# Keys chosen for all query tiles at once beside four products, attention by step, output to routing in one stage, end stages with all tiles on chip

**Trace summary.** The page is one execution under the profiler, slowest core; times in us unless marked ns, Lnnn a source line. Parts: engine busy times, 40 slices in busy tenths (PEclk is TensorE's granted clock), DMA queues, the critical chain, the costliest instruction groups (busy, mean ns, idle before and its releaser), DMA issues. The chain is left out here.

```text
span 5307.9 us, 56115 instructions
## 1 busy us (share of the span) xinstructions
PE 4043.9 (76%) x19540; PEld 3161.0 (60%) x19540; DVE 2834.7 (53%) x3457; ACT 1828.9 (34%) x2086; POOL 699.2 (13%) x669
## 2 busy tenths in 40 slices
PE   5799896288868299991999978467756755999940
PEld 0688564288866288771877766334435644877730
DVE  0321377443344788884234423358884434988833
ACT  0211054443332277772132211022222013777730
POOL 0000201132212012121000000011121011211101
PEclk7899998699989599995899999755678966999975
DMA  8421421412123499996122222320003466999943
GB/s 369 146 90 63 153 79 48 147 41 72 52 109 107 150 348 377 378 376 197 60 75 88 78 84 97 116 97 20 9 12 130 138 166 213 394 393 393 370 170 138
DMA packets 482851, 868.24 MB, mean 164 GB/s; under 512 B 58016, under 2 KB 182368, under 8 KB 476520
## 3 DMA queue, kind: packets, MB, share of 16 engines
q1 hardware_dynamic: 443400, 727.02, 39.1%
q0 software_dynamic: 26880, 93.65, 5.0%
q10 hardware_dynamic: 12384, 45.09, 2.2%
HBM read 716.18 MB, written 144.78 MB: 162 GB/s over the span
## 5 line engine op out<-in xcount | busy, mean ns | idle before, releaser
L1880 DVE TENSOR_TENSOR exp_w_rest<-exp_raw,exp_w_top 128x2048 fp32r<-128x2048 f32 x384 | 874.8, 2290 | 200.2 <-ACT exp_w_top L1787 198.3
L1787 ACT CAST exp_w_top<-exp_raw 128x2048 fp32r<-128x2048 f32 x384 | 735.0, 1914 | 339.0 <-DMA exp_raw<-in_moe_w 109.4
L1690 PE MATMUL exp_up<-exp_w_top,exp_xt_top 128*128 128x512 f32 x1024 | 410.8, 401 | 3.9 <-issue 2.9
L1691 PE MATMUL exp_up<-exp_w_rest,exp_xt_top 128*128 128x512 f32 x1024 | 408.9, 399 | 0.0
L1692 PE MATMUL exp_up<-exp_w_top,exp_xt_rest 128*128 128x512 f32 x1024 | 408.3, 399 | 0.0
L3967 PE MATMUL proj_acc<-proj_h_top,proj_w_top 128*128 128x512 f32 x800 | 323.4, 404 | 5.9 <-PE proj_acc L3969 5.9
L3968 PE MATMUL proj_acc<-proj_h_rest,proj_w_top 128*128 128x512 f32 x800 | 312.9, 391 | 0.0
L3969 PE MATMUL proj_acc<-proj_h_top,proj_w_rest 128*128 128x512 f32 x800 | 312.8, 391 | 0.0
L1690 PEld LDWEIGHTS exp_up<-exp_w_top,exp_xt_top 128*128 128x128 f32 x1024 | 194.8, 190 | 51.9 <-issue 4.9
L1692 PEld LDWEIGHTS exp_up<-exp_w_top,exp_xt_rest 128*128 128x128 f32 x1024 | 194.7, 190 | 47.9
L1691 PEld LDWEIGHTS exp_up<-exp_w_rest,exp_xt_top 128*128 128x128 f32 x1024 | 194.7, 190 | 46.7
(11 more groups left out here) (563 smaller groups left out, 9085.1 us busy)
## 6 DMA issues: line engine op xcount, KB each, us to landing
exp_raw<-in_moe_w SPq DMA_DIRECT2D x192, 1024.0 KB, 13.7
exp_raw<-in_w_gate SPq DMA_DIRECT2D x64, 1024.0 KB, 14.3
exp_raw<-in_w_up SPq DMA_DIRECT2D x64, 1024.0 KB, 11.6
exp_raw<-in_w_down SPq DMA_DIRECT2D x64, 1024.0 KB, 12.7
mod_w<-in_w_mod SPq DMA_DIRECT2D x48, 1024.0 KB, 17.6
proj_raw<-in_w_in SPq DMA_DIRECT2D x39, 1024.0 KB, 5.3
exp2x_raw<-in_moe_w SPq DMA_DIRECT2D x18, 1024.0 KB, 9.1
scratch_rows<-exp_y POOLq DMA_DIRECT2D x32, 512.0 KB, 6.6
```

Source lines behind the costliest of these rows:

```text
L1690: pe.matmul(out, l_top, w_top[s][:, cs], start=(kk == 0), stop=False)
L1691: pe.matmul(out, l_top, w_rest[s][:, cs], start=False, stop=False)
L1787: act.copy(w_top[slot(at, u, Q)][:, :], raw[slot(at, u, R)][:, :]).then_inc(top_done, 1)
L1880: dve.tensor_tensor(w_rest[s][:, :], raw[slot(at, u, R)][:, :], w_top[s][:, :].bitcast(F32), ALU.subtract).then_inc(rest_done, 1)
```

**Old kernel.**

| | us |
|---|---|
| median of 3 runs (5309.18 to 5313.65) | 5312.38 |
| the profiled execution | 5309.43 |
| its span in the trace | 5307.9 |
| `fin1`, 2417.5 to 2479.6 | 62.1 |
| `rnn_out`, `kvn`, `uk`, `uv`, 3160.1 to 3446.6 | 156.6, 28.6, 40.9, 60.4 |
| `dsa`, 3446.6 to 4024.7 | 578.1 |
| `att_out`, 4024.7 to 4156.4 | 131.7 |
| `out2`, `norm_moe2`, `route2`, 4156.4 to 4427.0 | 123.0, 41.2, 106.4 |
| `exp2`, 4427.0 to 5054.9 | 627.9 |
| `exp2x`, 5054.9 to 5198.7 | 143.8 |
| `fin2`, 5198.7 to 5307.8 | 109.1 |

**Reference program.**

```python
    score = jnp.einsum('bqh,bqhs->bqs', wib, relu(einsum('bqhd,bsd->bqhs', qib, k_idx))) * IDX_SCALE
    score = jnp.where(causal[None], score, -jnp.inf)
    _, sel = lax.top_k(score, topk)                    # 256 keys for each query
    # attention of 8 heads of 128 over the selected keys, with a slope times the distance
    ...
    y_a = (jax.nn.gelu(gr) * hr) @ w_rnn_out[l]        # rnn_t holds the left side, 1280 wide
    att = dsa_attention(q, rmsnorm(ckv, kv_norm_g[l]), qi, ki, wi, w_uk[l], w_uv[l])
    y_b = att @ w_att_out[l]
    ga, gb = jnp.split(jax.nn.sigmoid(mg), N_BRANCH, axis=-1)
    mix = (ga * y_a + gb * y_b) @ w_out[l]
    h = h + g1[:, None, :] * mix
    u2 = modulate_2(h, norm2_g[l], sh2, sc2)
    h = h + g2[:, None, :] * hier_moe(u2, ...)         # 32 experts in 4 groups, two for each token
    return rmsnorm(h, final_g)
```

**Modification.**

- `gemm_tok`, `norm_transpose`, `kv_norm` and `route_top2` are gone; `pick_and_project` and `project_route` are new; `sparse_attention` and `finish` are rewritten; `experts` is changed where `used` is given. The scratch tensors `c_t` and `h1_t` go and `pick` (1,024 x 1,024) comes.
- `pick_and_project` does the work of `rnn_out`, `kvn`, `uk`, `uv` and all index scores and selections. On TensorE 48 steps (6 tiles x 8 heads) of index scores run first, the last 32 of them each with one of the 32 groups of `uk` and `uv` behind it, then the 16 groups over `rnn_t`. ScalarE splits rows (top), takes the relu, empties the banks, stores `k_t` and `v`, and takes the gate's sigmoid; POOL makes the rest parts, gates, and stores `ya_t`. VectorE norms the latent, adds up the scores, and after step 48 counts for all six tiles in each of 32 rounds, with one small operation of either kind for all six (`taken`, `cand`). Its masks go to `pick`.
- `sparse_attention` loads masks from `pick` and keys and values in four pieces, and runs one flat loop over 64 steps (tile and head): at step i TensorE makes scores of i, turns and multiplies i-2, and transposes outputs in a bank of their own.
- `project_route` makes output product, residual, norm, transpose and logits tile by tile, then the routing. ScalarE and VectorE split factors. VectorE sums the tiles before each tile (`earlier`), and three matmuls give all positions and counts. The 16 scatters stay.
- `finish` loads all eight tiles at once from SP without waits, and POOL issues all 16 gathers up front, with no copies of the indices. The first weighting is done by ScalarE; the norm of a tile is one tile behind; SP stores.
- `experts` with `used`: POOL gathers a block ahead, the last time with a column of zeros as indices.

```diff
--- before.py
+++ after.py
...
-def norm_transpose(nc, name, k, src, g, shift, scale, out_t, out_n=None):
...
-def gemm_tok(nc, name, act_t, w, out, n0=0, residual=None, gain=None):
...
-        ib_all = ph.sb("idx_all", [P, blocks], U32)
+        ib_all = ph.sb("idx_all", [P, blocks + 1], U32)
...
                 if used is not None:
+                    pool.memset(ib_all[:, blocks:blocks + 1], 0)
+                    pool.drain()
+                    gather(0, 0)
+                    pool.wait_ge(xe_in[0], 16)
+
                     def body(b, at, par):
-                        gather(b, par)
+                        gather(b + 1, 1 - par)
                         prepare_store(b, par)
                         store(b, par)
                         end_store(b)
+                        pool.wait_ge(xe_in[1 - par], at[0] * 16 + (16 if par == 0 else 32))
...
+        x = ph.sb("x", [P, NT2, D])
+        m = ph.sb("m", [P, NT2, D])
+        m2 = ph.sb("m2", [P, NT2 if routed else 1, D])
...
-                with sp.Fori(0, NT2 // 2) as i:
-                    for half in range(2):
-                        t = i * 2 + half
-
-                        sp.wait_ge(o_done, t + 1)
-                        sp.dma_start(x[:, half, :], x1[bass.ds(t * P, P), :]).then_inc(x_in[half], 16)
...
+                for t in range(NT2):
+                    tile = slice(t * P, (t + 1) * P)
+                    if not routed:
+                        sp.dma_start(m[:, t, :], acc[tile, :]).then_inc(m_in[t], 16)
+                    sp.dma_start(x[:, t, :], x1[tile, :]).then_inc(x_in[t], 16)
+                for t in range(NT2):
+                    sp.wait_ge(o_done, t + 1)
+                    sp.dma_start(out[t * P:(t + 1) * P, :], x[:, t, :]).then_inc(stored, 16)
+                sp.wait_ge(stored, 16 * NT2)
...
+                if routed:
+                    pool.wait_ge(dest_in, 32)
+                    for t in range(NT2):
+                        pool.indirect_dma_start(out=m[:, t, :], out_offset=None, in_=rows,
+                                                in_offset=bass.IndirectOffsetOnAxis(ap=dst[:, 2 * t:2 * t + 1], axis=0)).then_inc(m_in[t], 16)
+                        pool.indirect_dma_start(out=m2[:, t, :], out_offset=None, in_=rows,
+                                                in_offset=bass.IndirectOffsetOnAxis(ap=dst[:, 2 * t + 1:2 * t + 2], axis=0)).then_inc(m2_in[t], 16)
...
+                def weigh(t):
+                    act.wait_ge(m_in[t], 16)
+                    act.activation(m[:, t, :], m[:, t, :], ACT.Copy, scale=gt[:, 2 * t:2 * t + 1]).then_inc(weighed, 1)
...
+                def add_expert(t):
+                    dve.wait_ge(m2_in[t], 16)
+                    dve.wait_ge(weighed, t + 1)
+                    dve.scalar_tensor_tensor(m[:, t, :], m2[:, t, :], gt[:, 2 * t + 1:2 * t + 2], m[:, t, :], ALU.mult, ALU.add).then_inc(added, 1)
...
+                for t in range(NT2):
+                    if routed:
+                        add_expert(t)
+                    gain_rows(t)
+                    add_rows(t)
+                    if t >= 1:
+                        norm(t - 1)
+                norm(NT2 - 1)
...
-def kv_norm(nc, name, k, c_t, g, out_t):
...
-def sparse_attention(nc, name, k, q_t, k_t, v, qi_t, kw, dist, causal, slopes, att_t):
+def sparse_attention(nc, name, k, q_t, k_t, v, pick, dist, causal, slopes, att_t):
...
+                for i in range(N + 6):
+                    if i < N:
+                        scores(i)
+                    if 2 <= i < N + 2:
+                        turn(i - 2)
+                        values(i - 2)
+                    t = (i - 4) // H - 1
+                    if t >= 0 and (i - 4) % H < 2:
+                        turn_out(t, (i - 4) % H)
...
+                for i in range(N + 6):
+                    if 2 <= i < N + 2:
+                        copies(i - 2)
+                    if i < N:
+                        exp(i)
+                    t = (i - 4) // H - 1
+                    if t >= 0 and (i - 4) % H < 2:
+                        take_out(t, (i - 4) % H)
...
+                for i in range(N + 3):
+                    if 3 <= i:
+                        out(i - 3)
+                    if i < N:
+                        biased(i)
...
-def route_top2(nc, name, k, h_t, w_group, w_expert, b_group, b_expert, tab, tok_of, dest_out, gate_out, extra_out, used_out):
...
+def pick_and_project(nc, name, k, kw, qi_t, causal, dist, pick, c_t, kv_g, w_uk, w_uv, k_t, v, act_t, w, gate_t, out_t):
+    H = IDX_H
+    FIRST = TOPK // P
...
+    XB, OB, AB = 3, 3, 4
+    KV = 4 * NT2
+    LAST = KV + 4 * UNITS
+    SHARED = 2 * (KC - 3 * R)
...
+                for n in range(N):
+                    index_scores(n)
+                    if n >= N - KV:
+                        latent_product(n - (N - KV))
+                for g in range(KV, LAST):
+                    product(g)
...
+                for n in range(N):
+                    relu(n)
+                    if n % 2 == 1 and n // 2 < 3 * R:
+                        top(n // 2)
+                    if n == 15:
+                        top_w(0)
+                    if n >= N - KV + 1:
+                        take(n - (N - KV) - 1)
+                        store_latent(n - (N - KV) - 1)
+                    if n in (20, 26, 32, 38):
+                        top(3 * R + (n - 20) // 6)
+                take(KV - 1)
+                store_latent(KV - 1)
+                for c in range(4, KC):
+                    top(3 * R + c)
+                top_w(1)
+                for q in range(4 * UNITS):
+                    sigmoid(q)
+                    take(KV + q)
...
+                for r in range(32):
+                    bit = 1 << (31 - r)
+                    for t in range(FIRST, NT2):
+                        i = t - FIRST
+                        limit = 0.0 if r == 0 else cand[:, i:i + 1].bitcast(F32)
+                        dve.tensor_scalar((rank if i % 2 == 0 else tied)[:, 0:(t + 1) * P], sel_of(t), limit, None, ALU.is_ge, ALU.add,
+                                          accum_out=count[:, i:i + 1])
+                        if i % 2 == 1:
+                            dve.drain()
+                    dve.tensor_scalar(taken[:, :], count[:, :], TOPK - 0.5, -1.0 if r == 0 else float(bit), ALU.is_ge, ALU.mult)
+                    dve.drain()
+                    if r == 0:
+                        dve.tensor_scalar(cand[:, :], taken[:, :], ~(1 << 30), None, ALU.bitwise_xor)
+                    else:
+                        dve.scalar_tensor_tensor(cand[:, :], cand[:, :], bit | (bit >> 1), taken[:, :], ALU.bitwise_xor, ALU.bitwise_xor)
...
+def project_route(nc, name, k, act_t, w_out, residual, gain, norm_g, shift, scale, w_group, w_expert, b_group, b_expert, tab,
+                  x1, x1_n, tok_of, dest_out, gate_out, extra_out, used_out):
...
+                for t in range(NT2):
+                    product(t, 0)
+                    if t >= 2:
+                        route(t - 2)
+                    product(t, 1)
+                    if t >= 1:
+                        turn_x(t - 1)
+                route(NT2 - 2)
+                turn_x(NT2 - 1)
+                route(NT2 - 1)
+                pe.wait_ge(both_done, 1)
+                pe.matmul(pos_ps[:, 0:NT2 * E], k.before[:, :], both[:, :, :].rearrange("p t e -> p (t e)"), start=True, stop=False)
+                pe.wait_ge(earlier_done, 1)
+                pe.matmul(pos_ps[:, 0:NT2 * E], k.ones[:, :], earlier[:, 0:NT2, :].rearrange("p t e -> p (t e)"), start=False, stop=True)
+                pe.matmul(cnt_ps[:, 0:E], k.ones[:, :], earlier[:, NT2, :], start=True, stop=True).then_inc(pos_ready, 1)
...
+                for t in range(NT2):
+                    dve.tensor_tensor(earlier[:, t + 1, :], earlier[:, t, :], both[:, t, :], ALU.add)
+                    dve.drain()
+                dve.sem_inc(earlier_done, 1)
...
-        gemm_t(nc, "rnn_out", s["rnn_t"], a["w_rnn_out_2"][0], s["ya_t"], gate_t=s["merge_t"][0:D])
-
-        kv_norm(nc, "kvn", k, s["p_t"][1024:1280], a["kv_norm_g_2"][0], s["c_t"])
-        gemm_t(nc, "uk", s["c_t"], a["w_uk_2"][0].rearrange("r h d -> r (h d)"), s["k_t"])
-        gemm_tok(nc, "uv", s["c_t"], [a["w_uv_2"][0].rearrange("r h d -> r (h d)")], s["v"])
-        sparse_attention(nc, "dsa", k, s["p_t"][0:1024], s["k_t"], s["v"], s["p_t"][1280:1792], s["kw"],
-                         c["dist"], c["causal"], c["slopes"], s["att_t"])
+        pick_and_project(nc, "pick", k, s["kw"], s["p_t"][1280:1792], c["causal"], c["dist"], s["pick"], s["p_t"][1024:1280], a["kv_norm_g_2"][0],
+                         a["w_uk_2"][0].rearrange("r h d -> r (h d)"), a["w_uv_2"][0].rearrange("r h d -> r (h d)"), s["k_t"], s["v"],
+                         s["rnn_t"], a["w_rnn_out_2"][0], s["merge_t"][0:D], s["ya_t"])
```

(40 more changed lines are left out.)

1570 lines of the change are left out of this document (824 added, 746 removed).

**Outcome.** The kernel now needs 6.8% less time.

The changed kernel takes 4,954.0 us (median of 4 runs, 4,939.8 to 4,959.3) against 5,310.9 for the kernel before (4 runs): a ratio of 0.9321, 95% interval 0.9309 to 0.9333. The forecast was 4,960 in 4,900 to 5,060. The profiled execution took 4,954.1 with a span of 4,952.5.

The account below looks back on a forecast made before the run. The kernel was taken as a chain of stages with barriers, so gains sum over stages: -18 + 114 - 313 - 71 - 13 - 51 = -352 from 5,309.4, said as 4,960 us, range 4,900 to 5,060.

Parts of the forecast that it names:

- the larger of 50 us of transfers and 40 of VectorE: Last closing stage: transfers set its time; with 8 for the ends 58 us, 51 less.
- 38 of transfers and 6 for the ends: First closing stage: DMA outlasts VectorE's 30; with first landing and last store 44 us, 18 less.
- rival 2: Picking: ScalarE and TensorE take turns in the 32 steps instead of overlapping, 74 us more, 5,034; 12%.
- 205 for 32: Picking: 32 counting rounds over six widths at 6.4 us each take 205 us.
- the product lies in VectorE's time: Picking: the product over rnn_t (113 plus some 20) hides in VectorE's 246 us; uncovered, it would cost up to 130.
- 166 + 28 + 10: Attention, TensorE's work in us: 166 at full clock, 28 more for tiles 0 to 2 running low, 10 for output transposes.
- 10 + 8 + 5 of start, end and dips: Attention: 10 us for the start, 8 for the end, 5 for later dips of the clock.
- Rival 1: Attention: the clock swings at a mean near 0.7, 48 us more, 5,008; 20%.
- Rival 4: Attention: selection was mostly hidden before, so the stage falls only to TensorE's share, 400 us, giving 5,095; 5%.
- rival 3: All rewritten stages: TensorE stays at 1.2 GHz, 51 us more than before, 5,360; 3%.
- the rule of the Trainium skill that the prediction weighs: Attention: continuously busy TensorE keeps the full clock, only idle gaps lose it; stage 237 us, sum 28 us shorter.
- half of two waits: Extra blocks: gathering a block ahead saves half of two gather waits, as weight splits come late next; 13 us less.

Follow-up runs that it names:

- e8_scale: The changed kernel with the first weighting of an expert's rows back on VectorE instead of ScalarE: 4,960.9 us, ratio 0.9341.
- e1_psum: The changed kernel with the small result `taken` of each counting round in PSUM instead of SBUF: 4,935.0 us, ratio 0.9281.
- e4_late: The changed kernel with the product over rnn_t held back until all 32 counting rounds are over: 5,014.6 us, ratio 0.9441.
- e7_each: The changed kernel with the two small counting operations and their drains done for each tile instead of once a round: 5,040.6 us, ratio 0.9498.
- p4_pick: The kernel before with only the picking stage and the attention by step: 5,121.8 us, ratio 0.9635.
- e3_warm: The changed kernel with 560 unused matmuls at the end of picking and 40 unused transposes at the attention's start: 4,947.8 us, ratio 0.9306.
- the four parts alone: The kernel before with only the new finish, gather, output to routing, or picking and attention: 5,250.0, 5,298.0, 5,240.9 and 5,121.8 us.

**Why the prediction was right, by its own steps.**

- **Closing stages.** First: 43.3 for 44. Last: 62.8 for 58. The mechanism I named for the last, the larger of 50 us of transfers and 40 of VectorE, was the wrong one of the two (e8_scale): it is 14 us until the first gathers have landed, then VectorE's 39.2 with 3.4 us of waits for the statistics and 1.0 for the second gathers, and 4 us for the last store. I had 8 for the ends; they were nearer 20. The first stage looks the same, so that its 44 was right by luck: VectorE starts 7.1 us in, then works 29.0 with only 2.8 of waits, none of them for a transfer, and the end takes 3.6. The forecast had 38 of transfers and 6 for the ends. The DMA share was 0.79 and 0.72, not over 0.8.
- **Picking.** Start and steps: 155 for 150, a step 3.2 for 2.95. TensorE and ScalarE did not take turns, so rival 2 fell. The round: 6.24 for 6.4. Masks: 45 for 46. The step that failed in size is "205 for 32": it was 218 (the other 5 of the 18 are in the start and the steps), since I priced a round by a row in which POOL left VectorE alone and didn't ask what POOL would do beside it. e1_psum shows those 18.8 us and takes them back. That the product lies in VectorE's time was right (e4_late: 61.6 more without that cover), and so was the saving by one pair of small operations a round (e7_each: 91 for the 82 that I had in it).
- **Attention.** 250.5 for 265. TensorE's busy time was 200 for the 166 + 28 + 10 forecast, its waits for the copy 35.2 for 38, tiles 0 and 1 and half of tile 2 low and from tile 3 on full, nearly as I let them run. The rest, 10 + 8 + 5 of start, end and dips, was 15 (250.5 - 200.0 - 35.2) in place of 23. Rival 1 (a mean of 0.7) fell: 0.87. Rival 4 fell with it, and rival 3: product stages and late tiles stood at 1.00.
- **The low tiles.** By the rule of the Trainium skill that the prediction weighs (TensorE: Matmul & The Clock Gate, Why this matters for your kernels), the stage would have been at the full clock throughout; the traces do not agree for these tiles. In five profiles of this order (changed kernel, p4_pick, e1_psum, e3_warm, e8_scale) tiles 1 and 2 stood at 0.50 and 0.70 to 0.76 with TensorE busy for 20.6 of 24.9 us in tile 1, in two (e4_late, e7_each) at 0.93 and 1.00 or 0.86 and 1.00, with the same instructions. So my 28 for it was near for this execution and not for every one; the difference is 13 us, of the order by which the changed kernel's runs differ (4,939.8 to 4,959.3), though that those runs differ by it is only argued. What tips it stays open: the good outcome came once with TensorE busy until 6.9 us before the stage (e4_late) and once with TensorE idle for 242 us before it (e7_each).
- **Output to routing.** 192 for 199 to 200. From the last logits to the first scatter 22.7 for 22.5, from there to the barrier 24.6 for 24.5; the first tile, the seven after it and the norm and logits of the last took 145 for 152.
- **Extra blocks.** -18.6 for -13: I took half of two waits, since three weight splits would be late next. That was right: the two waits for gathers (15.57 and 12.75) went, but in both blocks TensorE now waits 7.55 instead of 1.40 for VectorE, which has three weight splits to do first (6.68 us). That leaves 16.0, and the first block lost 1.4. What the forecast left out is TensorE's busy time, 64.3 for 68.6, at a mean clock of 0.76 for 0.71: 4.3 us.
- **The sum over stages** held by windows (the four parts alone).

**What to carry to other kernels.**

Price a pass by what the other engines do at that time, too: a pass over six columns cost 3.96 us beside a POOL pass and 0.17 without, and one operand in PSUM took 18.8 us off a stage. Where two dependent runs of matmuls wait for another engine's copy between them, put an independent run there; it gave 28 us in the tiles in which the clock was the same and, with the clock's earlier rise, 51. Before calling a wait gone, look at what waits next: the extra blocks gave back 12 of 28 us to the next one. Judge parts by their windows between barriers, which repeated here to 1 to 3 us (but for the attention, with its two outcomes), not by medians of totals that wander by 10.

**What the runs showed that I had not expected.**

- The clock in a stage with short gaps has two outcomes for the same instructions: 24.85 or 16.20 us for tile 1, the first at 0.50 with TensorE busy for 20.64 of them. 560 matmuls at the full clock, ended 13.7 us before the stage, didn't bring the good one. With the scores moved, tile 1 stood at 1.00 in both profiles.
- VectorE's accumulating count is not delayed by POOL (at most 1.28 us beside a POOL pass, 1.27 in the earlier trace rows), while its smallest pass waits for POOL's end.
